# Moving the first norm's token factor behind the first projections, with GpSimd multiplying finished products in place

## The chip, the cores and the metric

The kernel runs on one core of a Trainium2 chip. The metric is device time in microseconds (us) of one execution, as the median over runs. TensorE (PE) does the matrix products, VectorE (DVE) and ScalarE (ACT) the elementwise work, GpSimd (POOL) some additions, and SyncE (SP) issues the weight loads.

## The reference

Two transformer blocks run one after the other on 256 tokens of width 1024, all in float32. The first block begins with

```python
h = rms_norm(x, attn_norm[l])
proj = h @ w_in[l]
(aq, ak, av, iq, ik, iw, bq, bf, bi, bg, cq, ckv, ckpe, gate_logits) = jnp.split(proj, split_pts, axis=-1)
```

with `rms_norm(x, g) = x * rsqrt(mean(x*x) + eps) * g`. The reciprocal root is one number for each token, the gain `g` one for each input feature. The slices of `proj` feed three branches: a sparse attention (`aq, ak, av`) whose keys are chosen by an indexer (`iq, ik, iw`: 8 heads, relu of the logits, weighted by `iw`, the best 64 keys), a gated linear recurrence (`bq, bf, bi, bg`), and a latent attention (`cq, ckv, ckpe`, each with a norm of its own and a second projection). Sigmoid gates (`gate_logits`) weigh the three results. A feed-forward layer closes the block; the second block is of the same kind with other attentions.

Since the token's factor is the same for all features of a token, `(x*g*r) @ w` equals `r * ((x*g) @ w)`.

## The kernel before

Activations lie transposed, feature on partition, as eight chunks (k = 0 to 7) of 128 features by 256 tokens. A float32 product is made of three passes: each weight tile is loaded into `raw` (two slots), rounded by ACT into `whi` (`split_high`, line 1193), and DVE writes the rest `wlo = raw - whi` (`split_low`, line 1573). The activations `hs` have a high and a low half in the same way. One block is 128 output features: eight chunks by three matmuls of 128x256, added up in one of four PSUM banks (`one_region` 687, `block_t` 693). A tile is one weight load, mostly two blocks, used in order 0 to 188. Tile 0 has the blocks kik (rope key and index key) and iq 0, tile 1 iq 1 and iq 2, tile 2 iq 3, tile 3 av and iw, tiles 4 to 10 ak, aq, cq, ckv and bf (fourteen blocks, projT_b 0 to 13), 11 and 12 bq, 13 and 14 bi, 15 and 16 bg, 17 to 20 and 24 to 31 the gates.

Each engine runs its own queue in order; all follow one list written by hand, `order_of_work` (line 189). There `5a` and `5b` are the two halves of tile 5 on PE and the reading of their blocks, `H6` the high split of tile 6 on ACT, `L6` its low split on DVE, and other names are steps of the branches. So on DVE the steps `top_a0` to `top_d1` (the choice of the best 64 keys) stand between the low splits of tiles 4 to 12.

The opening: ACT squares the eight chunks of x as they land, PE sums them with a matmul of ones into `area_t`, ACT makes `xr`, the token factor, by a logarithm and an exponential (`norm` 1338, `rms_factor` 1379). Then DVE forms `x * gain * xr` chunk by chunk (line 1761), ACT rounds it into the high half (`hs_high` 1325), DVE subtracts for the low half (`hs_low` 1720), and PE's `first_tile` (716) follows chunk by chunk with both blocks of tile 0 side by side. Until then PE multiplies ones to stay busy (`keep_warm` 734).

The loads of SP (line 633) wait until DVE has split what lies in the slot: tile g needs 2g-2 low halves. The first two tiles are cut otherwise (`pieces` 505): half (0,0) is kik out of slot 0, half (0,1) iq 0 and half (1,0) iq 1 out of slot 1, half (1,1) iq 2 and tile 2 iq 3 out of the second load of slot 0.

ACT copies most finished blocks of the first block from PSUM to SBUF (`BY_SCALAR`, 601; semaphore `copied`); kik is copied as two halves, and ACT issues two DMAs that double the keys (1269, 1270). POOL runs, in order, `chunk_resets`, `sum_latent_squares`, `clear_recurrence` and then the sums of later stages (2240 to 2243).

Of the kernel before, what the change touches and what calls it, by code (L numbers as in the profile page):

```python
# [188 lines left out]
def order_of_work():  # L189
# [132 lines left out]
def takes_t(s):  # L322
    return (s.startswith(("norm", "dsa_t", "mla_t", "fox_t", "sb_t", "hgrn_n"))
            or s in ("column4", "bias5", "mla_norm", "lev1", "lev2", "lev3", "lev4", "lev5", "lev6", "lev7"))
# [7 lines left out]
def build(nc, a, out_t):  # L332

    with ExitStack() as ctx:
# [35 lines left out]
        sq = at("sq", (KD, T), hs_off)  # L370
# [40 lines left out]
        bi = arena("bi", 19728, (NT, B_H * P))  # L411
        cq = arena("cq", 20752, (3, T))
# [167 lines left out]
        def late_gain(step, k):  # L580
# [22 lines left out]
                     for k in range(c)}  # L603
        LEFT_PSUM, counted = {}, {"copied": 0, "block_freed": 0}
        for n_ in range(N_BLOCKS):
            by = "copied" if n_ in BY_SCALAR else "block_freed"
            counted[by] += 1
            LEFT_PSUM[n_] = (by, counted[by])

# [8 lines left out]
        def _(sp):  # L618
# [34 lines left out]
            for g, (name, i, n, _) in enumerate(TILES):  # L653
# [14 lines left out]
                if g >= 2:  # L668
                    load(a[name][i], g % 2, n, 2 * g - 2)
# [13 lines left out]
        def _(pe):  # L683
# [67 lines left out]
            def factor_column():  # L751

                pe.wait_ge(S("factor_made"), 1)
                t = take_t("column4")
# [16 lines left out]
            def tile(g, part):  # L771
# [8 lines left out]
                if (g in HS_BEFORE or g in MS_BEFORE) and name != "w_fvl":  # L780
                    if part == 0:
# [42 lines left out]
                elif name == "w_fvl":  # L824
# [4 lines left out]
                    for half in (part,):  # L829
# [15 lines left out]
                        elif (i, half) == (1, 0):  # L845
                            factor_column()
# [64 lines left out]
            def have(*blocks):  # L911
                for n in blocks:
                    by, count = LEFT_PSUM[n]
# [84 lines left out]
            def step(name):  # L998
# [5 lines left out]
                elif name.startswith("bias"):  # L1004
                    bias_sums(int(name[4:]))
                    if name == "bias0":
                        keep_warm(BLOCKS["kik"], 6)
# [19 lines left out]
                elif name.startswith("dsa_s"):  # L1027
                    tt = int(name[5])
                    have(BLOCKS["projT_b"] + 4)
# [151 lines left out]
        def _(act):  # L1181
# [72 lines left out]
            def tile(g, part):  # L1254
# [4 lines left out]
                for n in ENDING.get(g, []):  # L1259
# [4 lines left out]
                    if n == BLOCKS["kik"]:  # L1264
# [60 lines left out]
            def hs_high(value_sem, value_base, src):  # L1325

                for k in range(KD):
                    act.wait_ge(S(value_sem), value_base + k + 1)
                    fn(hs[:, k, 0:T], src(k), ACT.Copy).then_inc(S("hs_hi"), 1)

# [7 lines left out]
            def norm(name):  # L1338
# [45 lines left out]
            def step(name):  # L1384
# [8 lines left out]
                elif name.startswith("idx"):  # L1393
                    tt, hg = int(name[3]), int(name[4])
                    act.wait_ge(S("a_full"), TURN_A[name] + 1)
                    if tt:
                        act.wait_ge(S("scored"), 1)
                    fn(relu_l[:, 4 * hg:4 * hg + 4, 0:keys(tt)], area_a[:, :, 0:keys(tt)], ACT.Relu,
                       scale=IDX_D ** -0.5 * IDX_H ** -0.5).then_inc(S("a_freed"), 1)
# [6 lines left out]
                elif name == "input_squares":  # L1406
                    act.wait_ge(S("copied"), LEFT_PSUM[BLOCKS["projT_b"] + 9][1])
# [36 lines left out]
                elif name == "decay_xa":  # L1444
                    act.wait_ge(S("copied"), LEFT_PSUM[BLOCKS["projT_b"] + 13][1])
# [21 lines left out]
                elif name == "hgrn_gate":  # L1467
                    load_set(SILUS)
                    act.wait_ge(S("copied"), LEFT_PSUM[BLOCKS["bg"] + 3][1])
# [8 lines left out]
                elif name.startswith("gate_sigmoid"):  # L1478
# [5 lines left out]
                    by, count = LEFT_PSUM[BLOCKS[last[0]] + last[1]]  # L1484
# [78 lines left out]
        def _(dve):  # L1563
# [18 lines left out]
            def read_block(n):  # L1582
# [36 lines left out]
                elif n - BLOCKS["avw"] in (0, 1):  # L1619
                    tt = n - BLOCKS["avw"]  # L1620
                    v.tensor_copy(av[:, tt, :], bank[:, 0:P])
                    v.tensor_copy(iw[:, tt, :], bank[:, P:AVW]).then_inc(S("block_freed"), 1)
# [14 lines left out]
                else:  # L1637
                    for name, buf, first in (("bi", bi, 0), ("kv_c", vc, 4)):
                        if n - BLOCKS[name] - first in (0, 1):
                            v.tensor_copy(buf[:, n - BLOCKS[name] - first, :], bank[:, :])\  # L1640
                                .then_inc(S("block_freed"), 1)
                            break
                    else:
                        raise AssertionError(n)
# [75 lines left out]
            def hs_low(name, k, src):  # L1720
                dve.wait_ge(S("hs_hi"), KD * HS_ORDER.index(name) + k + 1)
                v.tensor_tensor(hs[:, k, T:2 * T], src, hs[:, k, 0:T].bitcast(F32), ALU.subtract)\
                    .then_inc(S("hs_lo"), 1)
# [24 lines left out]
            def norm(name):  # L1748
# [3 lines left out]
                split_low(0, 0)  # L1752
                dve.wait_ge(S("t_freed"), TURN_T[name] + 1)
# [126 lines left out]
            def step(name):  # L1880
                if name in NORMS:
                    norm(name)
                elif name == "tables":
# [474 lines left out]
```

## Time and profile before

| what | us |
|---|---|
| median of 3 runs (1049.63 to 1050.15) | 1049.81 |
| the profiled execution | 1050.89 |
| its span, first to last instruction | 1049.1 |

The profiled execution is 1.08 us above the median, and 1.79 us of it lie around its span. A row of the timeline gives the start, the busy time, engine, line, operation, output and inputs, how many are merged, and in brackets the idle time of the engine before it and what ended that. Matmul rows overlap: a new 128x256 matmul starts every 0.11 us or so, though one is shown as 0.28 us long. Line 685 is the matmul helper and line 1183 the helper of ACT, so such rows are told apart by their tiles.

### The profile page before, as it was taken

What the parts mean: (1) busy time and instruction counts of PE and PEld (TensorE: products, weight loads), DVE (VectorE), ACT (ScalarE), POOL (GpSimd) and SP (SyncE); (2) the same over time, 40 slices, a digit from 0 to 9 for tenths busy, and PEclk for the clock granted to TensorE, in tenths of its full rate; (3) what the DMA queues carried; (4) which work ended last, traced back from release to release, by engine and by line L of the source; (5) the groups of instructions that cost most, each with busy time, mean ns of one, the idle gap of its engine ahead of it and who ended that gap; (6) DMA issues with size and microseconds to landing.
All of it is one profiled execution on the core that took longest, in us unless ns stands there. A gap on an engine that the chain in (4) does not pass through costs nothing.

```text
span 1049.1 us, 22214 instructions
## 1 busy us (share of the span) xinstructions
PE 1038.7 (99%) x8760; PEld 1011.4 (96%) x8760; DVE 745.9 (71%) x1098; ACT 579.9 (55%) x880; POOL 77.7 (7%) x92
## 2 busy tenths in 40 slices
PE   9999999999999999999999999999999999999998
PEld 7999998999999999999999999898899999999998
DVE  6899998747876666657666667668977876665666
ACT  4556755576565554556544445455666665454453
POOL 0000000002310000111000001041001300000110
PEclk9999999999999999999999999999999999999999
DMA  6456523345455554665655456555435555564663
GB/s 220 148 182 210 201 97 111 124 158 200 169 195 200 200 200 142 202 205 181 221 184 191 152 192 217 181 181 182 140 121 201 194 183 191 195 209 140 195 228 121
DMA packets 32444, 187.81 MB, mean 179 GB/s; under 512 B 3832, under 2 KB 7552, under 8 KB 14720
## 3 DMA queue, kind: packets, MB, share of 16 engines
q1 hardware_dynamic: 31472, 185.58, 50.9%
q0 software_dynamic: 416, 1.06, 0.4%
q8 instruction: 43, 0.70, 0.3%
q10 hardware_dynamic: 496, 0.33, 0.2%
q14 instruction: 17, 0.14, 0.0%
HBM read 184.98 MB, written 1.06 MB: 177 GB/s over the span
## 4 chain that ended last, share of the span: by engine, by line
PE 83%; DVE 8%; ACT 2%; issue 1%; DMA 1%; DVEq 0%; ACTq 0%
PE acc L685 79%; DVE wlo L1579 3%; PE area_a L685 3%; PE area_t L685 2%; ACT whi L1183 1%; DMA raw<-in_w_qk 1%; DVE score L1809 1%; PE area_t L951 1%; DVE work L1822 0%; DVE st L1820 0%; DVE mask L1784 0%; ACT he L1183 0%; DVE st L1769 0%; ACT L1213 0%; DVE qk L1611 0%
## 5 line engine op out<-in xcount | busy, mean ns | idle before, releaser
L685 PE MATMUL acc<-hs,whi 128*128 128x256 f32 x3584 | 618.1, 278 | 1.7 <-DVE wlo L1579 1.1
L685 PEld LDWEIGHTS acc<-hs,whi 128*128 128x128 f32 x3584 | 539.2, 187 | 8.5 <-issue 4.5
L685 PE MATMUL acc<-hs,wlo 128*128 128x256 f32 x1792 | 495.0, 276 | 0.0
L1183 ACT ACTIVATE whi<-raw 128x1024 fp32r<-128x1024 f32 (+3 forms) x379 | 357.1, 978 | 168.3 <-PE acc L685 114.5
L1579 DVE TENSOR_TENSOR wlo<-raw,whi 128x1024 fp32r<-128x1024 f32 (+4 forms) x259 | 276.8, 1109 | 96.6 <-ACT whi L1183 95.5
L685 PEld LDWEIGHTS acc<-hs,wlo 128*128 128x128 f32 x1792 | 335.6, 187 | 0.2
L685 PE MATMUL acc<-hid,whi 128*128 128x256 f32 x1056 | 180.1, 276 | 0.4 <-DVE wlo L1579 0.3
L685 PEld LDWEIGHTS acc<-hid,whi 128*128 128x128 f32 x1056 | 159.2, 188 | 0.8 <-DVE wlo L1579 0.8
L685 PE MATMUL acc<-hid,wlo 128*128 128x256 f32 x528 | 145.8, 276 | 0.0
L1667 DVE TENSOR_TENSOR wlo<-raw,whi 128x1024 fp32r<-128x1024 f32 x120 | 141.2, 1218 | 4.7 <-ACT whi L1183 4.7
L1680 DVE TENSOR_TENSOR hbuf<-acc,sbuf 128x256 f32<-128x256 f32 x66 | 28.0, 424 | 114.0 <-PE acc L685 110.6
L685 PEld LDWEIGHTS acc<-hid,wlo 128*128 128x128 f32 x528 | 99.1, 188 | 0.0
L1183 ACT ACTIVATE sbuf<-gbuf 128x256 f32<-128x256 f32 x66 | 27.5, 417 | 126.8 <-DVE gbuf L1673 126.8
L685 PE MATMUL acc<-ms,whi 128*128 128x256 f32 x256 | 44.3, 278 | 0.0
L685 PEld LDWEIGHTS acc<-ms,whi 128*128 128x128 f32 x256 | 38.6, 188 | 0.3
L685 PE MATMUL acc<-whi,hs 128*128 128x512 f32 (+1 forms) x128 | 37.6, 370 | 0.3 <-DVE wlo L1579 0.3
L2191 POOL TENSOR_TENSOR sq_sum<-sq_ring 128x256 f32<-128x256 f32 x5 | 5.0, 1000 | 433.1 <-ACT sq_ring L1183 433.1
L2191 POOL TENSOR_TENSOR sq_sum<-sq_sum,sq_ring 128x256 f32<-128x256 f32 x30 | 28.3, 943 | 116.1 <-ACT sq_ring L1183 116.1
L2179 POOL TENSOR_TENSOR mixed<-mixed,up 128x256 f32<-128x256 f32 x24 | 17.7, 770 | 241.5 <-DVE up L1609 241.5
L685 PE MATMUL acc<-ms,wlo 128*128 128x256 f32 x128 | 35.4, 276 | 0.0
L1183 ACT ACTIVATE hid<-hbuf 128x256 f32 (+1 forms) x66 | 26.6, 403 | 10.5 <-DVE hbuf L1680 10.5
L1697 DVE TENSOR_TENSOR hid<-hbuf,hid 128x256 f32 (+1 forms) x66 | 27.7, 419 | 2.9 <-ACT hid L1183 2.9
(316 smaller groups left out, 1028.2 us busy)
## 6 DMA issues: line engine op xcount, KB each, us to landing
raw<-in_w_gu SPq DMA_DIRECT2D x66, 1024.0 KB, 4.8
raw<-in_w_dn SPq DMA_DIRECT2D x48, 704.0 KB, 4.2
raw<-in_w_up SPq DMA_DIRECT2D x10, 1024.0 KB, 4.7
raw<-in_w_gates1b SPq DMA_DIRECT2D x8, 1024.0 KB, 4.8
raw<-in_w_out SPq DMA_DIRECT2D x8, 1024.0 KB, 4.8
raw<-in_w_qk SPq DMA_DIRECT2D x8, 1024.0 KB, 4.8
raw<-in_w_gates SPq DMA_DIRECT2D x8, 1024.0 KB, 4.7
raw<-in_w_projT_b SPq DMA_DIRECT2D x7, 1024.0 KB, 4.8
```

Source lines behind the costliest of these rows:

```text
L685: return nc.tensor.matmul(out, w, m, start=start, stop=stop, skip_group_check=True)
L951: m = nc.tensor.transpose(t[:, 512 * c + P * h:512 * c + P * (h + 1)], probs[:, h, P * c:P * (c + 1)], ident)
L1183: return nc.scalar.activation(out, in_, f, **kw)
L1579: m = v.tensor_tensor(to, src, hi.bitcast(F32), ALU.subtract)
L1667: v.tensor_tensor(wlo[:, 1 - j, c], raw[:, 1 - j, c], whi[:, 1 - j, c].bitcast(F32), ALU.subtract).then_inc(S("w_lo"), 1)
L1680: v.tensor_tensor(hbuf[:, j, :], acc[(n0 + 2 * j + 1) % 4][:, 0:T], sbuf[:, j, :], ALU.mult)\
L1697: v.tensor_tensor(hid[:, t - 1, T:2 * T], hbuf[:, 1 - j, :], hid[:, t - 1, 0:T].bitcast(F32), ALU.subtract).then_inc(S("hid_lo"), 1)
L1809: ins = v.scalar_tensor_tensor(sc, relu_l[:, i, 0:ks], iw[:, tt, h:h + 1], into, ALU.mult, ALU.add)
L2179: nc.gpsimd.tensor_tensor(mixed[:, k, :], mixed[:, k, :], up[:, u % 4, :], ALU.add)\
L2191: nc.gpsimd.tensor_tensor(sq_sum[:], before, sq_ring[:, k % 2, :], ALU.add)\
```

## The change

The gain alone goes into `hs`; nothing of the products waits for `xr`. ACT writes the high half straight from x with the gain as scale, and DVE the low half by one instruction a chunk (`first_low`). PE's opening does kik alone first and iq 0 after it. The token factor comes in later: POOL multiplies 43 finished blocks in SBUF by `xr` in place, after ACT's copy (semaphore `scaled`); av, iw and bi are multiplied by the factor as a column, one number a partition, as DVE reads them out of PSUM; the queries iq and aq are left unscaled, and the column goes into the scale of the relu and of the score instead. PE makes the columns by two small products (`column0`), DVE reads them. SP issues the two key DMAs, after POOL, in the place behind the load of tile 3. Tiles 2 and 3 are loaded after 1 and 3 low halves (before: 2 and 4). `bound0` and `mask1` stand between the two low halves of tile 1. Six warming products become two.

```diff
-    work("distances mask0 drel norm0 bias0 H1 L1")
-    work("0a 0b bound0 mask1 H2 L2")
-    work("1a 1b bias1 mask2 H3 L3")
+    work("distances mask0 drel norm0 bias0 H1 L1a bound0 mask1 L1b")
+    work("0a 0b H2 L2")
+    work("1a 1b mask2 column0 bias1 H3 L3")
...
+        SCALED = [BLOCKS[b] + k for b, ks in (("kik", range(1)), ("projT_b", (0, *range(5, 14))), ("bq", range(B_H)),
+                                              ("bg", range(4)), ("gates1a", range(8)), ("gates1b", range(16)))
+                  for k in ks]
...
-                    load(a[name][i], g % 2, n, 2 * g - 2)
+                    load(a[name][i], g % 2, n, {2: 1, 3: 3}.get(g, 2 * g - 2))
+                if g == 3:
+                    sp.wait_ge(S("scaled"), scaled_by(BLOCKS["kik"]))
+                    sp.dma_start(kpe[ROPE:P, :], kpe[0:ROPE, :]).then_inc(S("keys_doubled"), 16)
+                    sp.dma_start(ik[0:ROPE, :], ik[ROPE:P, :]).then_inc(S("keys_doubled"), 16)
...
+            def opening_tile():
+
+                for b in range(2):
+                    bank_free(b)
+                    half_ready(0, b)
+                    for k in range(KD):
+                        if b == 0:
+                            pe.wait_ge(S("hs_lo"), k + 1)
+                        c = (b * KD + k) * P
+                        m = one_region(acc[b], whi[:, 0, c:c + P], wlo[:, 0, c:c + P], hs[:, k, :],
+                                       k == 0, k == KD - 1)
+                    m.then_inc(S("block_done"), 1)
...
-                        keep_warm(BLOCKS["kik"], 6)
+                        keep_warm(BLOCKS["kik"], 2)
+                elif name == "column0":
+                    factor_column(name)
...
-                        act.wait_ge(S("copied"), LEFT_PSUM[n][1])
-                        act.dma_start(kpe[ROPE:P, :], kpe[0:ROPE, :]).then_inc(S("keys_doubled"), 16)
-                        act.dma_start(ik[0:ROPE, :], ik[ROPE:P, :]).then_inc(S("keys_doubled"), 16)
...
-                split_high(0, 0)
+                act.wait_ge(S("vec_loaded"), 16)
+                for k in range(KD):
+                    if k == KD // 2:
+                        split_high(0, 0)
+                    fn(hs[:, k, 0:T], x[:, k, :], ACT.Copy, scale=late_gain(name, k)).then_inc(S("hs_hi"), 1)
+                split_high(0, 1)
                 act.wait_ge(S("t_full"), TURN_T[name] + 1)
                 rms_factor(xr[:], area_t[:, 0, :], D, "t_freed")
-                split_high(0, 1)
-                hs_high("h_value", 0, lambda k: tmp[:, k % 4, :])
...
                 elif name == "input_squares":
-                    act.wait_ge(S("copied"), LEFT_PSUM[BLOCKS["projT_b"] + 9][1])
+                    act.wait_ge(S("scaled"), scaled_by(BLOCKS["projT_b"] + 9))
...
-                    v.tensor_copy(av[:, tt, :], bank[:, 0:P])
-                    v.tensor_copy(iw[:, tt, :], bank[:, P:AVW]).then_inc(S("block_freed"), 1)
+                    c = st[:, 106 + tt:107 + tt]
+                    v.tensor_scalar(av[:, tt, :], bank[:, 0:P], c, None, ALU.mult)
+                    v.tensor_scalar(iw[:, tt, :], bank[:, P:AVW], c, None, ALU.mult).then_inc(S("block_freed"), 1)
...
+            def first_low(k):
+                dve.wait_ge(S("hs_hi"), k + 1)
+                v.scalar_tensor_tensor(hs[:, k, T:2 * T], x[:, k, :], late_gain("norm0", k),
+                                       hs[:, k, 0:T].bitcast(F32), ALU.mult, ALU.subtract).then_inc(S("hs_lo"), 1)
...
                 dve.wait_ge(S("vec_loaded"), 16)
-                g = norm_of(name)
                 for k in range(KD):
-                    if k == 2:
-                        split_low(0, 1)
-                    if k >= 2:
-                        hs_low(name, k - 2, tmp[:, (k - 2) % 4, :])
-                    v.scalar_tensor_tensor(tmp[:, k % 4, :], x[:, k, :], vec[:, g + k:g + k + 1], xr[:],
-                                           ALU.mult, ALU.mult).then_inc(S("h_value"), 1)
-                for k in (KD - 2, KD - 1):
-                    hs_low(name, k, tmp[:, k % 4, :])
+                    if k == KD // 2:
+                        split_low(0, 0)
+                    first_low(k)
+                split_low(0, 1)
...
-            chunk_resets()
-            sum_latent_squares()
-            clear_recurrence()
+            def scale(n):
+
+                pool.wait_ge(S("copied"), LEFT_PSUM[n][1])
+                if n == BLOCKS["kik"]:
+                    pool.wait_ge(S("t_freed"), TURN_T["norm0"] + 1)
+                    nc.gpsimd.tensor_tensor(kpe[0:ROPE, :], kpe[0:ROPE, :], xr[0:ROPE, :], ALU.mult)
+                    nc.gpsimd.tensor_tensor(ik[ROPE:P, :], ik[ROPE:P, :], xr[ROPE:P, :], ALU.mult)\
+                        .then_inc(S("scaled"), 1)
+                else:
+                    nc.gpsimd.tensor_tensor(SUM_DEST[n], SUM_DEST[n], xr[:], ALU.mult).then_inc(S("scaled"), 1)
+
+            for n in SCALED:
+                if n == BLOCKS["projT_b"] + 5:
+                    chunk_resets()
+                scale(n)
+                if n == BLOCKS["projT_b"] + 9:
+                    sum_latent_squares()
+                elif n == BLOCKS["bq"] + 3:
+                    clear_recurrence()
```

Not shown: the readers of scaled blocks wait for `scaled` in place of `copied` (the scores of the sparse attention, `decay_xa`, `level_m0`, the gates' sigmoids), and `bi`, the relu and the score take the column in the same way as av.

## Rows read from the trace of the kernel before

**Rows 1.** The page: busy time of each engine, and the granted clock by fortieths.
```profile
PE 1038.7 (99%) x8760; PEld 1011.4 (96%) x8760; DVE 745.9 (71%) x1098; ACT 579.9 (55%) x880; POOL 77.7 (7%) x92
...
PEclk9999999999999999999999999999999999999999
```

**Rows 2.** Busy time by stretches: window, length, PE, PEld, DVE, ACT, POOL, clock, DMA.
```profile
42.40:92.90 50.50, 49.96 (x421) 48.45 (x421) 48.13 (x108) 27.46 (x42) 3.26 (x5) 1.00 0.54 183
92.90:122.00 29.10, 28.62 (x201) 26.32 (x200) 26.32 (x38) 22.83 (x28) 0.96 (x1) 1.00 0.52 182
165.00:240.00 75.00, 75.00 (x607) 71.16 (x606) 47.52 (x59) 45.80 (x74) 0.00 (x0) 1.00 0.38 132
```

**Rows 3.** Waits of PE from 27 to 300 us: total, times, longest.
```profile
PE area_a L685 <- DVE hk L1965: 0.5, 1, 0.5
...
PE acc L685 <- DVE wlo L1579: 0.3, 1, 0.3
```

**Rows 4.** Timeline of DVE, 42 to 93 us: low splits and the choice of keys.
```profile
67.25 2.36 DVE L1579 TENSOR_TENSOR wlo<-raw,whi 128x1024 fp32r<-128x1024 f32 x2
...
70.05 3.61 DVE L1809 SCALAR_TENSOR_TENSOR score<-relu_l,iw,score 128x256 f32<-128x256 f32 x7
73.69 2.36 DVE L1579 TENSOR_TENSOR wlo<-raw,whi 128x1024 fp32r<-128x1024 f32 x2
...
77.94 0.43 DVE L1820 MAX8 st<-work 128x8 f32<-128x256 f32 x1
...
79.91 2.36 DVE L1579 TENSOR_TENSOR wlo<-raw,whi 128x1024 fp32r<-128x1024 f32 x2
```

**Rows 5.** Timeline of the opening, all engines, in order of time.
```profile
7.74 2.06 ACT L1183 ACTIVATE sq<-x 128x256 f32<-128x256 f32 x6 [0.27 <-DMA x<-in_xT]
...
11.67 1.15 ACT L1183 ACTIVATE whi<-raw 128x512 fp32r<-128x512 f32 x2 [1.88 <-DMA raw<-in_w_projT_a]
...
12.73 0.46 ACT L1183 ACTIVATE xr<-area_t,epsb 128x256 f32<-128x256 f32 x1
12.86 1.29 DVE L1579 TENSOR_TENSOR wlo<-raw,whi 128x512 fp32r<-128x512 f32 x2 [2.23 <-ACT whi L1183]
...
13.54 1.04 ACT L1183 ACTIVATE whi<-raw 128x1024 fp32r<-128x1024 f32 x1
...
14.86 1.22 DVE L1579 TENSOR_TENSOR wlo<-raw,whi 128x1024 fp32r<-128x1024 f32 x1
...
16.11 0.33 SPq L635 DMA_DIRECT2D raw<-in_w_projT_a  x1
...
23.19 0.50 PE L685 MATMUL acc<-hs,whi 128*128 128x256 f32 x2 [0.65 <-DVE wlo L1579]
...
23.45 1.06 ACT L1183 ACTIVATE whi<-raw 128x1024 fp32r<-128x1024 f32 x1 [1.58 <-DMA raw<-in_w_projT_a]
...
24.55 1.22 DVE L1579 TENSOR_TENSOR wlo<-raw,whi 128x1024 fp32r<-128x1024 f32 x1 [1.41 <-ACT whi L1183]
```

**Rows 6.** Groups by line and shape up to 300 us: busy and mean ns, idle before.
```profile
L1183 ACT ACTIVATE hs<-x,vec 128x256 fp32r<-128x256 f32 x8 | 4.0, 503 | 6.3 <-DVE x L1594 6.3
...
L1761 DVE SCALAR_TENSOR_TENSOR tmp<-x,vec,xr 128x256 f32<-128x256 f32 x8 | 3.8, 479 | 0.0
```

**Rows 7.** Timeline of POOL: additions beside one-input and two-input work of DVE.
```profile
77.48 2.25 POOL L2207 TENSOR_TENSOR nsq<-nsq 128x256 f32<-128x256 f32 x3 [21.50 <-ACT nsq L1183]
...
272.64 0.92 POOL L2179 TENSOR_TENSOR mixed<-mixed,up 128x256 f32<-128x256 f32 x1
```

**Rows 8.** DVE beside those additions near 272 us: fastest, median, slowest ns; one alone.
```profile
L1735 DVE TENSOR_TENSOR ms<-mixed,ms x8: 411/412/955, 269.2 to 274.4; 128x256 fp32r<-128x256 f32 x8
...
272.88 0.95 DVE L1735 TENSOR_TENSOR ms<-mixed,ms 128x256 fp32r<-128x256 f32 x1
```

**Rows 9.** Timeline of ACT: copies of finished blocks, two of many.
```profile
67.46 0.39 ACT L1183 ACTIVATE cq<-acc 128x256 f32<-128x256 f32 x1 [0.44 <-PE acc L685]
...
72.90 0.38 ACT L1183 ACTIVATE ckv<-acc 128x256 f32<-128x256 f32 x1 [0.44 <-PE acc L685]
```

More of the change, by code:

```diff
@@ L323, in takes_t @@
     return (s.startswith(("norm", "dsa_t", "mla_t", "fox_t", "sb_t", "hgrn_n"))
-            or s in ("column4", "bias5", "mla_norm", "lev1", "lev2", "lev3", "lev4", "lev5", "lev6", "lev7"))
+            or s in ("column0", "column4", "bias5", "mla_norm", "lev1", "lev2", "lev3", "lev4", "lev5", "lev6", "lev7"))
 TURN_A, TURN_T = area_turns(takes_a), area_turns(takes_t)
@@ L411, in build @@
         bi = arena("bi", 19728, (NT, B_H * P))
+        sq = arena("sq", 17680, (KD, T))
         cq = arena("cq", 20752, (3, T))
@@ L608, in build, with scaled_by @@
             LEFT_PSUM[n_] = (by, counted[by])
+        def scaled_by(n):
+            return SCALED.index(n) + 1
         def freed_before(n):
@@ L749, in square_sums, with factor_column @@
                 m.then_inc(S("t_full"), 1)
-            def factor_column():
-                pe.wait_ge(S("factor_made"), 1)
-                t = take_t("column4")
+            def factor_column(step):
+                if step == "column4":
+                    pe.wait_ge(S("factor_made"), 1)
+                else:
+                    pe.wait_ge(S("con_loaded"), 16)
+                t = take_t(step)
                 for tt in range(NT):
@@ L780, in tile @@
                 if (g in HS_BEFORE or g in MS_BEFORE) and name != "w_fvl":
-                    if part == 0:
+                    if part == 0 and g == 0:
+                        opening_tile()
+                    elif part == 0:
                         first_tile(g, first_of[name][0])
@@ L845, in tile @@
                         elif (i, half) == (1, 0):
-                            factor_column()
+                            factor_column("column4")
                     if i == 0 and part:
@@ L912, in have @@
                 for n in blocks:
-                    by, count = LEFT_PSUM[n]
+                    by, count = ("scaled", scaled_by(n)) if n in SCALED else LEFT_PSUM[n]
                     pe.wait_ge(S(by), count)
@@ L1028, in step @@
                     tt = int(name[5])
-                    have(BLOCKS["projT_b"] + 4)
+                    have(BLOCKS["projT_b"], BLOCKS["projT_b"] + 4)
                     o = take(name)
@@ L1323, in down @@
                     tile(g, 1)
[L1325 to L1329, printed above, removed]
             def mixed_high(i, chunks):
@@ L1397, in step @@
                         act.wait_ge(S("scored"), 1)
+                    act.wait_ge(S("columns_scaled"), 1)
                     fn(relu_l[:, 4 * hg:4 * hg + 4, 0:keys(tt)], area_a[:, :, 0:keys(tt)], ACT.Relu,
-                       scale=IDX_D ** -0.5 * IDX_H ** -0.5).then_inc(S("a_freed"), 1)
+                       scale=st[:, 108 + tt:109 + tt]).then_inc(S("a_freed"), 1)
                 elif name.startswith("dsa_s"):
@@ L1483, in step @@
                         ("gates2", 8 * b + 7)
-                    by, count = LEFT_PSUM[BLOCKS[last[0]] + last[1]]
+                    n = BLOCKS[last[0]] + last[1]
+                    by, count = ("scaled", scaled_by(n)) if n in SCALED else LEFT_PSUM[n]
                     act.wait_ge(S(by), count)
@@ L1637, in read_block @@
                 else:
[L1638 to L1642, printed above, removed]
-                    else:
-                        raise AssertionError(n)
+                    tt = n - BLOCKS["bi"]
+                    if tt in (0, 1):
+                        v.tensor_scalar(bi[:, tt, :], bank[:, :], st[:, 106 + tt:107 + tt], None, ALU.mult)\
+                            .then_inc(S("block_freed"), 1)
+                    else:
+                        assert n - BLOCKS["kv_c"] in (4, 5)
+                        v.tensor_copy(vc[:, n - BLOCKS["kv_c"] - 4, :], bank[:, :]).then_inc(S("block_freed"), 1)
             def tile(g, part):
@@ L1718, in _, with factor_columns @@
             HS_ORDER = ("norm0", "norm1", "norm2", "norm4", "norm5", "norm6")
[L1720 to L1723, printed above, removed]
+            def first_low(k):
+                dve.wait_ge(S("hs_hi"), k + 1)
+                v.scalar_tensor_tensor(hs[:, k, T:2 * T], x[:, k, :], late_gain("norm0", k),
+                                       hs[:, k, 0:T].bitcast(F32), ALU.mult, ALU.subtract).then_inc(S("hs_lo"), 1)
+            def factor_columns():
+                dve.wait_ge(S("t_full"), TURN_T["column0"] + 1)
+                v.tensor_copy(st[:, 106:106 + NT], area_t[:, 0, 0:NT]).then_inc(S("t_freed"), 1)
+                dve.wait_ge(S("t_freed"), TURN_T["column0"] + 1)
+                v.tensor_scalar(st[:, 108:108 + NT], st[:, 106:106 + NT], IDX_D ** -0.5 * IDX_H ** -0.5, None, ALU.mult)
+                v.tensor_scalar(st[:, 110:110 + NT], st[:, 106:106 + NT], float(P) ** -0.5, None, ALU.mult)\
+                    .then_inc(S("columns_scaled"), 1)
+                dve.wait_ge(S("columns_scaled"), 1)
             def late_low(n):
@@ L1882, in step @@
                     norm(name)
+                elif name == "column0":
+                    factor_columns()
                 elif name == "tables":
```

12 lines of the change are left out of this document (5 added, 7 removed).

## The prediction

> **What bounds the kernel now.** I read the page first. PE is busy for 99% of the span, DVE for 71%, POOL for 7%, and the granted clock is full in every fortieth [rows 1]. So time is won only where PE has nothing to do, or where it does what need not be done. The waits of PE after 27 us are few [rows 3]; what is left is the opening, where the first product on real activations comes behind the low split that ends at 16.08, and a second hole of 0.65 us follows before 23.19 [rows 5].
>
> Then I read the busy time by stretches, since the change hands work to POOL that DVE could feel. From 42 to 93 us PE is busy for 49.96 of 50.50 us and DVE for 48.13 [rows 2]. These two run side by side with no room on either. DVE's timeline shows why: the choice of the best keys (scores, maxima) stands between the low splits of the weights [rows 4]. The 0.3 us for which PE waits on a low split [rows 3] is tile 10, behind the split of 79.91. The reader is to see that in this stretch a microsecond more on DVE is a microsecond more on PE. From 165 to 240 us DVE has 27 of 75 us free [rows 2].
>
> **The opening, removed and added.** Now the order is: squares, sum, `xr` (12.73 to 13.6), then per chunk multiply, round, subtract, with the low split of iq 0 between them (14.86 to 16.08) [rows 5]. Afterwards ACT needs no factor. From the last square at 9.80: four gain copies, 0.50 each [rows 6], to 11.80; the high split of kik, 1.15, to 12.95; four more copies to 14.95; the split of iq 0, 1.04, to 16.0; `xr`, two times 0.45, to 16.9; the split of iq 1, 1.04, to 17.95. `xr` is later than before, but nobody of the opening waits for it.
>
> DVE: the low split of kik takes 1.29 and ends at 14.3. Its four last chunk instructions have three operands like line 1761, 0.48 each [rows 6], so they end at 16.2; the low split of iq 0, 1.22, at 17.45; that of iq 1, behind its high half, at 19.2. DVE gives up eight multiplications of 0.48 in all.
>
> PE: a block is 24 matmuls at 0.114, 2.74 us. Kik runs from 14.4 to 17.15 (its last chunk is ready at 16.2), iq 0 waits to 17.55 and ends at 20.3, iq 1 follows at once and ends at 23.05. Before, iq 1 ran from 23.19 to 25.93 [rows 5]. So PE is ahead by 2.9 us there.
>
> The next block, iq 2, needs the second load of slot 0. It was issued at 16.11, when iq 0's low half was done; ACT got it at 23.45, 7.3 us later, and waited 1.58 us for it [rows 5]. It may now go out when kik's half is done, at 14.3, so 1.8 us earlier. If it takes as long again, it lands at 21.65; high split 1.06, low split 1.22 and two handovers give 24.05, against 25.93 before. **The opening gives 1.9 us**: the load decides, not PE. The bounds are 0 (the loads queued ahead of it finish no sooner, so it lands at 23.4 as before) and 2.9 (it lands by 20.6). I take 1.9, the shift of its issue.
>
> The rest of the opening is small. Four fewer warming products take nothing from the path: two end ahead of 14.4, and the pause of 0.65 us before 23.19 left the clock full [rows 1, 5]. The two key DMAs leave ACT and stand on SP behind the load of tile 3; the next load on SP, tile 4, waits for low halves that come later than the keys, so nothing is held up, and if it were, tile 4's low split only opens the stretch at 42.4 us [rows 2]. `column0` is two small products on PE, under 0.2 us, and about 0.5 us on DVE, behind a step in which DVE waits for ACT anyway (1.41 idle ahead of 24.55, [rows 5], and more such until 42 us). `mask1` is only moved. Scaling av, iw and bi while reading them costs what the copy did; the column as a scale of the relu may add 0.1 us.
>
> **The 43 products on POOL.** One addition of 128x256 takes POOL 0.74 to 0.75 us [rows 7]: 43 are 32 us on an engine that has them. A block comes every 2.74 us, so POOL keeps up. Of its steps that stand in the same queue, the clearing of the recurrence waits for DVE's sums of the decays, late in the stretch of 93 to 122 us, and holds the four products of bg, which nobody needs so early; the sums of the latent squares are later by one product, and the factor that needs them has several microseconds. ACT waits for one product, 0.75 us, ahead of `input_squares`, and the high split of tile 10 behind it is still ahead of DVE's turn.
>
> What costs is DVE. At 77.48 POOL's three additions ran beside maxima, which read one tensor in SBUF: 0.43 for each maximum and 0.75 for each addition, no loss [rows 4, 7]. Near 272 us, where DVE reads two tensors in SBUF, its instruction took 0.95 instead of 0.41 and POOL's 0.92 [rows 7, 8]: each waits for the other, and DVE loses **0.54 us a meeting**. Low splits and scores read two. Up to tile 12 eleven products fall into the stretch without room: ak, three cq, two ckv, four bf, one bq. Their copies end at 67.85 or 73.28, say [rows 9], beside a low split and the scores [rows 4]; bf falls beside maxima. The price of a meeting lies between 0 and 0.54, the number between 0 and 11. I take six meetings (ak, cq, ckv) at the full price, since the next DVE instruction follows at once there: 3.2 us. Behind tile 12 DVE has some idle time (26.32 busy of 29.10, [rows 2]) and I add 0.2 us, for the four products of bg that POOL releases just where PE waits 0.5 us for `hk` [rows 3]. Products of gates1b cost nothing, by DVE's free time from 165 to 240.
>
> The Trainium skill, page "SBUF — State Buffer", section "Who interferes with whom", has it that a two-input VectorE instruction and a GpSimd instruction that reads SBUF exclude each other, and that the loser waits for the whole of the other. By that a meeting costs up to POOL's whole 0.74 us and six of them 4.4, which would make the sum +2.7 us; the row with 0.54 decides here.
>
> **The sum.** -1.9 + 3.2 + 0.2 = +1.5 us. Against the profiled execution (1050.89, of which 1.79 lie around the span) that is 1052.4; this execution is 1.08 above the median of 1049.81, so the forecast for the median is 1051.3. About 0.2%, 2.1 us, is what a measurement of this kernel can tell from no change, so this counts as no difference.
>
> **The rivals.**
>
> A, the forecast: the opening's gain is eaten by DVE meeting POOL. For it speak the 0.95 us and the missing room from 42 to 93. Its own range goes from four meetings and the largest gain (2.2 + 0.2 - 2.9 = -0.5) to eight meetings (4.3 + 0.2 - 1.2 = +3.3): 1049.3 to 1053.1. Chance 0.45.
>
> B, few meetings: the products fall beside maxima and gaps, as at 77.48, or DVE's delays are taken up between steps; one or two cost something. Then the opening stands: -2.9 + 0.5 = -2.4, 1047.4; with the load at 1.9 and no meeting, 1047.9. Against it: seven of the eleven arrive where DVE has two-input work. Chance 0.25.
>
> C, all eleven meet, one mechanism in one place, DVE's key choice between tiles 5 and 12: 11 x 0.54 = 5.9, and 5.9 + 0.2 - 1.9 = +4.2, 1054.0. From eight meetings on (4.3 + 0.2 - 1.9 = +2.6) the kernel is measurably slower. For it: a delayed DVE meets products that it would have missed. Against it: four of the eleven now lie beside maxima. Chance 0.18.
>
> D, the change doesn't open the kernel earlier: the second load of slot 0 lands at 23.4 as before, since a megabyte of constants is queued ahead of it, and PE waits at iq 2 for what it gained. Then 0 + 3.2 + 0.2 = +3.4, 1053.2. For it: that load took 7.3 us behind them. Chance 0.12.
>
> **How the numbers follow.** A gives 0.02 to faster, 0.30 to no difference and 0.13 to slower (its range ends above 1051.9); B 0.18 faster and 0.07 same; C 0.01 same and 0.17 slower; D 0.04 same and 0.08 slower. Together: faster 0.20, same 0.42, slower 0.38. The likeliest is A, 1051.3. The range for 8 in 10 goes from 1047.2, just below B, to 1054.4, just above C; what lies outside is the rest of B (larger gain than 2.9) and of C (more than eleven meetings, or costs in the recurrence).
>
> **What would show it.** In the profile of the changed kernel: the first real matmul at about 14.4, kik alone, a wait of 0.4 us before iq 0; the second load of slot 0 issued at 14.3, and PE waiting about 1 us for a low split before iq 2, which starts at 24.05. If iq 2 starts at 23.1, the load was no bound; if at 25.9, D holds. Low splits, scores and scans of 42 to 93 us that take 0.5 us longer than now, five to seven of them, show A; PE's waits for low splits at tiles 9 to 12 should then add up to about 3 us instead of 0.3. If DVE's instructions keep their length, B holds and A is wrong. POOL should show 44 multiplications at 0.75 to 1.3 us, and no engine should wait for one longer than 1 us. A granted clock below full in the opening would be something that no row here shows.

## The result and the profile after

The changed kernel takes **1055.44 us** (median of 6 runs, 1054.79 to 1056.12) against 1049.81 before: a ratio of 1.0052, 95% interval 1.0042 to 1.0063. It is slower by 5.6 us. The forecast was no difference (1051.3), and the time lies above its range. The profiled execution took 1056.12 us, 1.8 of them around its span of 1054.3; before, the span was 1049.1, so the trace has 5.2 of the difference.

The page, beside [rows 1]: POOL has 49 us more work, DVE 12 us more, and PE is as busy as ever, which says nothing yet.

```profile
PE 1039.5 (99%) x8756; PEld 1011.7 (96%) x8756; DVE 757.7 (72%) x1093; ACT 580.8 (55%) x880; POOL 127.0 (12%) x136
```

The waits of PE from 27 to 300 us, beside [rows 3] (total, times, longest). Waits for low splits grow from 0.3 to 3.5 us, those for `qn` (queries of the latent attention that ACT copies out of the accumulators) from 1.3 to 2.2, those for `hk` (keys of the recurrence, which DVE multiplies in place) from 0.5 to 1.2.

```profile
PE acc L696 <- DVE wlo L1606: 3.5, 4, 1.2
PE acc L696 <- ACT qn L1214: 2.2, 1, 2.2
PE area_a L696 <- DVE hk L1998: 1.2, 1, 1.2
PE area_a L696 <- ACT relu_l L1214: 0.7, 1, 0.7
PE area_a L696 <- ACT qpe L1214: 0.5, 1, 0.5
```

The busy time by stretches of the changed kernel, beside [rows 2]: from 42 to 93 us DVE is as busy as before and PE has lost 2.5 us. In the third stretch, which the prediction leaves out, DVE works 40.88 of 43 us and PE is busy for 1.0 us less than before (39.81 against 40.80). In the fourth the granted clock is no longer full.

```profile
42.40:92.90 50.50, 47.47 (x400) 46.31 (x399) 48.21 (x105) 25.70 (x40) 13.96 (x16) 1.00 0.53 179
92.90:122.00 29.10, 28.42 (x199) 26.15 (x198) 27.40 (x35) 21.10 (x25) 7.17 (x6) 1.00 0.53 188
122.00:165.00 43.00, 39.81 (x336) 38.73 (x335) 40.88 (x49) 21.78 (x43) 12.26 (x12) 1.00 0.36 126
165.00:240.00 75.00, 73.76 (x575) 69.66 (x576) 52.19 (x60) 46.79 (x79) 16.50 (x14) 0.98 0.35 120
```

The same third stretch before the change:

```profile
122.00:165.00 43.00, 40.80 (x348) 40.15 (x348) 39.30 (x49) 23.84 (x50) 0.00 (x0) 1.00 0.37 126
```

Stretches of the clock shift against each other, so I took eight products of PE that both kernels have and compared their starts (from PE's timeline, us). A negative shift is a start earlier than before. The last columns are kernels of the experiments below, as shifts against before: e1 without products, e2 with the early and e3 with the late ones alone, e8 and e9 with all of them at other times.

| PE starts | before | after | shift | e1 | e2 | e3 | e8 | e9 |
|---|---|---|---|---|---|---|---|---|
| bias sums, end of the opening | 28.80 | 26.49 | -2.3 | -2.4 | -2.4 | -2.1 | -2.0 | -2.8 |
| index scores idx11 | 51.31 | 49.58 | -1.7 | -1.8 | -1.8 | -1.6 | -1.4 | -2.2 |
| latent norm | 86.81 | 87.61 | +0.8 | -1.9 | +0.7 | -1.6 | -1.5 | -2.3 |
| rope of the key | 98.57 | 100.34 | +1.8 | -1.9 | +1.7 | -1.6 | -0.2 | -1.4 |
| first level, lev0 | 121.60 | 124.14 | +2.5 | -1.9 | +1.7 | -0.9 | -0.2 | -1.4 |
| transposes dsa_t0 | 151.66 | 155.26 | +3.6 | -1.9 | +1.7 | +0.2 | -0.2 | -1.4 |
| rope of the queries | 164.41 | 170.15 | +5.7 | -1.8 | +1.7 | +2.3 | -0.1 | -1.4 |
| transposes mla_t0 | 196.51 | 202.25 | +5.7 | -1.8 | +1.7 | +2.3 | +0.8 | -1.0 |

So the opening brings 2.3 us, of which 0.6 are lost again up to idx11, where PE waits 0.7 us for the relu (0.3 before). Then 3.5 us are lost up to the rope of the key, 0.8 up to lev0, 1.1 up to dsa_t0, and 2.1 at one place between 157 and 170 us. From there to 600 us the distance stays; that the spans differ by 5.2 and not by 5.7 is due to losses of the profile of before near 724 and 984 us, which e1, e2 and e3 don't have either. The first row also varies by itself: in the profiles here that have the early load it lies between -2.0 and -2.8.

**The opening**, beside [rows 5]. The second load of slot 0 goes out at 14.08 instead of 16.11, ACT has its data at 20.86 instead of 23.45, and iq 2 starts at 23.23, where before iq 1 had only begun at 23.19. PE still waits 0.65 us for that low split, and ACT 3.83 for the data: the load is the bound.

```profile
14.11 0.50 PE L696 MATMUL acc<-hs,whi 128*128 128x256 f32 x2 [0.32 <-DVE wlo L1606]
...
14.08 0.33 SPq L642 DMA_DIRECT2D raw<-in_w_projT_a  x1
...
20.86 1.06 ACT L1214 ACTIVATE whi<-raw 128x1024 fp32r<-128x1024 f32 x1 [3.83 <-DMA raw<-in_w_projT_a]
...
23.23 0.50 PE L696 MATMUL acc<-hs,whi 128*128 128x256 f32 x2 [0.65 <-DVE wlo L1606]
```

**The meetings.** Products of POOL and the instructions of DVE beside them (POOL's timeline, then DVE's). The pair of low splits takes 2.90 instead of the 2.36 of [rows 4], and the product that came while one was running takes 1.46 or 1.19 instead of 0.74. The products of bg meet `hk`, which takes 1.91 for four instructions; e1 below has 1.14 there. Behind that, two products of gates1a meet two more instructions of DVE with two inputs, 1.07 and 1.23 instead of 0.69 and 0.68 in e1.

```profile
66.39 1.46 POOL L2282 TENSOR_TENSOR cq<-cq,xr 128x256 f32<-128x256 f32 x1 [1.97 <-ACT cq L1214]
...
74.55 1.19 POOL L2282 TENSOR_TENSOR ckv<-ckv,xr 128x256 f32<-128x256 f32 x1 [1.98 <-ACT ckv L1214]
...
121.80 1.62 POOL L2282 TENSOR_TENSOR bg<-bg,xr 128x256 f32<-128x256 f32 x2
...
149.47 2.85 POOL L2282 TENSOR_TENSOR gates<-gates,xr 128x256 f32<-128x256 f32 x2 [8.32 <-ACT gates L1214]
```

```profile
66.03 2.90 DVE L1606 TENSOR_TENSOR wlo<-raw,whi 128x1024 fp32r<-128x1024 f32 x2
...
73.93 2.90 DVE L1606 TENSOR_TENSOR wlo<-raw,whi 128x1024 fp32r<-128x1024 f32 x2
...
122.18 1.91 DVE L1998 TENSOR_SCALAR hk<-hk,st 128x256 f32<-128x256 f32 x4
...
150.64 1.07 DVE L1908 TENSOR_TENSOR he<-he,hk 128x512 f32<-128x512 f32 x1
151.64 1.23 DVE L1909 TENSOR_TENSOR he<-he,bq 128x512 f32<-128x512 f32 x1
```

**The last 2.1 us.** The blocks of tile 22 need accumulators that ACT empties (`qn`). ACT does that behind its exponentials, these behind DVE's sparse scores. DVE starts these 4.5 us later than before (159.54 against 155.00), and PE, at the products that they read (155.76 against 152.10), is only 3.7 later. PE pauses for 2.21 us (1.27 before), and in this profile the products behind the pause run at a granted clock of 0.50, the lower of TensorE's two levels (1.2 of 2.4 GHz). A pair that takes 0.39 elsewhere takes 0.63; the block takes 3.9 us instead of 2.3, while the wait for `qpe` behind it falls from 0.9 to 0.5. 0.9 + 1.6 - 0.4 = 2.1. The DVE rows, before and after, then PE's of the changed kernel:

```profile
155.00 1.22 DVE L1900 SCALAR_TENSOR_TENSOR d_sc<-area_a,bias 128x1024 f32<-128x1024 f32 x1
```

```profile
159.54 1.27 DVE L1933 SCALAR_TENSOR_TENSOR d_sc<-area_a,st,bias 128x1024 f32<-128x1024 f32 x1
```

```profile
165.76 0.79 PE L696 MATMUL acc<-cqs,whi 128*128 128x256 f32 x2 [2.21 <-ACT qn L1214]
166.35 0.41 PE L696 MATMUL acc<-cqs,wlo 128*128 128x256 f32 x1
166.57 0.63 PE L696 MATMUL acc<-cqs,whi 128*128 128x256 f32 x2
```

The windows of that place in the changed kernel (the figure behind POOL's is the granted clock):

```profile
164.00:166.00 2.00, 0.24 (x1) 0.24 (x2) 1.85 (x3) 2.00 (x9) 0.00 (x0) 0.94 0.00 0
166.00:168.00 2.00, 2.00 (x10) 2.00 (x11) 1.97 (x3) 2.00 (x3) 0.00 (x0) 0.50 0.03 8
168.00:170.00 2.00, 1.67 (x10) 1.46 (x8) 2.00 (x3) 0.97 (x4) 0.00 (x0) 0.71 0.00 0
```

### The profile page after: what moved, and what is told of

It reads as the page before. It is cut to its first block, busy times and chain, and to the rows that moved or that the text cites. A ratio compares the mean times of both kernels' runs of the same rounds, so it can differ in the third digit from the quotient of the medians.

```text
span 1054.3 us, 22250 instructions
## 1 busy us (share of the span) xinstructions
PE 1039.5 (99%) x8756; PEld 1011.7 (96%) x8756; DVE 757.7 (72%) x1093; ACT 580.8 (55%) x880; POOL 127.0 (12%) x136
## 4 chain that ended last, share of the span: by engine, by line
PE 79%; DVE 12%; ACT 2%; issue 1%; DMA 1%; DVEq 0%; ACTq 0%
PE acc L696 75%; DVE wlo L1606 5%; PE area_a L696 2%; PE area_t L696 1%; ACT whi L1214 1%; DMA raw<-in_w_qk 1%; DVE score L1840 1%; DVE work L1853 1%; PE area_t L980 1%; DVE st L1851 1%; ACT he L1214 0%; DVE h L2014 0%; DVE he L1908 0%; DVE st L1800 0%; DVE he L1882 0%
## 5 line engine op out<-in xcount | busy, mean ns | idle before, releaser
L1606 DVE TENSOR_TENSOR wlo<-raw,whi 128x1024 fp32r<-128x1024 f32 (+4 forms) x259 | 283.8, 1136 | 94.9 <-ACT whi L1214 93.9
L2282 POOL TENSOR_TENSOR gates<-gates,xr 128x256 f32<-128x256 f32 x24 | 26.4, 1108 | 92.7 <-ACT gates L1214 92.6
```

The costliest lines, as they stand in the source:

```text
L1606: m = v.tensor_tensor(to, src, hi.bitcast(F32), ALU.subtract)
L2282: nc.gpsimd.tensor_tensor(SUM_DEST[n], SUM_DEST[n], xr[:], ALU.mult).then_inc(S("scaled"), 1)
```

## The experiments

The theory: the products meet DVE instructions and hold them up, at a price that is paid wherever DVE's next result is waited for; the opening's gain stands. The rivals: the longer way through POOL's queue and its semaphores, or the new order of the opening, is what costs.

**e1, no products; e2, only the early ones; e3, only the late ones; e4, memsets instead.** The edit, with the condition True in e1 and e4, "n is bg or later" in e2, "n is ahead of bg" in e3; in e4 the memset takes the whole unused tile and waits for the one before it:

```diff
                 pool.wait_ge(S("copied"), LEFT_PSUM[n][1])
+                if CONDITION:
+                    if n == BLOCKS["kik"]:
+                        pool.wait_ge(S("t_freed"), TURN_T["norm0"] + 1)
+                    i = SCALED.index(n)
+                    nc.gpsimd.memset(tmp[:, 0, i:i + 1], 1.0).then_inc(S("scaled"), 1)
-                if n == BLOCKS["kik"]:
+                elif n == BLOCKS["kik"]:
```

> The changed kernel with its 43 GpSimd multiplications left out (the first norm's factor is missing from the copied products; each one is replaced by a one-column memset of an unused tile that signals in its place, so that all waits and the earlier load stay). Theory, the products hold up VectorE operations that they overlap: all that came behind the opening goes, and the opening's -2.2 us stands: 1055.4 - 7.9 = 1047.5 us (1046.8 to 1048.5). Rival, the consumers wait for the longer way ScalarE, GpSimd, semaphore and the keys' doubled transfers on SyncE: the way stays, only the 0.7 us of each product goes from it, 1052 us or more. Rival, the new order of the opening itself is what costs later: about 1055 us.

Measured: 1048.13 us, ratio to before 0.9982 (0.9973 to 0.9991). The way through POOL is all there and costs nothing; the shift of -1.8 or -1.9 holds from idx11 on. Both rivals fall. PE's waits from 27 to 300 us are those of before:

```profile
PE acc L696 <- ACT qn L1214: 1.3, 1, 1.3
PE area_a L696 <- ACT qpe L1214: 0.9, 1, 0.9
PE area_a L696 <- ACT relu_l L1214: 0.7, 1, 0.7
PE area_a L696 <- DVE hk L1998: 0.5, 1, 0.5
PE acc L696 <- DVE wlo L1606: 0.2, 1, 0.2
```

> The changed kernel with the products of bg, gates1a and gates1b alone left out (28 of 43; the gates lack the factor). Theory, each stretch pays for its own meetings: the 3.9 us that came behind tile 12 go (0.8 up to lev0, 1.1 up to dsa_t0, 2.1 at the wait for qn), the 4.0 us of tiles 5 to 12 stay: 1051.5 us (1050.8 to 1052.3). Rival, what showed behind tile 12 is the delay of tiles 5 to 12 collected later by VectorE's queue: 1053.5 to 1055.4 us.

Measured: 1051.74 us, ratio 1.0017 (1.0008 to 1.0027). The early products cost 1051.74 - 1048.13 = 3.6 us, and nothing of it is collected later: its shift is +1.7 from the rope of the key on.

> The changed kernel with the products of kik, ak, cq, ckv, bf and bq left out (15 of 43), those of bg, gates1a and gates1b kept. Theory, each stretch pays for its own: 1047.5 + 3.9 = 1051.4 us (1050.5 to 1052.3), and the wait for qn is again near 2 us with a slow clock behind it. Rival, the late part only shows because VectorE came late out of tiles 5 to 12: 1047.5 to 1049.5 us, with a wait for qn near the 1.3 us of before.

Measured: 1051.69 us, ratio 1.0013 (1.0004 to 1.0022). The late products cost 3.6 us too, and the shifts go up in the same three steps as in the whole change (0.7, 1.1, 2.1), with a wait for `qn` of 2.2 us. With e1, 1048.13 + 3.61 + 3.56 = 1055.30, against 1055.44 measured for the whole: the two halves add up. Of its eleven executions six have a mean granted clock of 0.998 (1051.4 to 1052.6 us), the others 0.999 or 1.000 (1050.7 to 1051.7): so the clock falls in some executions and not in others; that it falls behind the pause is shown by the profiles alone.

> Each of the 43 products replaced by a memset of 128x1024 of an unused tile (0.95 us each by rows 8's memset, longer than the 0.74 us of a product; the factor is missing from the copied products): GpSimd is as busy, but only writes. Theory, it is the products' two operands that are read while VectorE reads two that make VectorE wait: as without products, 1047.5 us (1046.8 to 1048.5), and no low split longer than 1.25 us. Rival, any GpSimd access of that length holds VectorE: 1055 us or more.

Measured: 1053.70 us, ratio 1.0032 (1.0021 to 1.0042); the profiled execution took 1052.08. Neither theory nor rival gave this time, and the trace says why. (The expectation's 0.95 us are those of POOL's memset of `resetc`, 128x1024, at 54.84 us before the change; rows 8 hold no memset.) Beside a low split, with two inputs, a memset costs nothing:

```profile
66.08 0.96 POOL L2282 MEMSET tmp<- 128x1024 f32 x1 [1.76 <-ACT cq L1214]
...
65.35 2.36 DVE L1606 TENSOR_TENSOR wlo<-raw,whi 128x1024 fp32r<-128x1024 f32 x2
```

but the four tensor_scalars of `hk`, with one input in SBUF, and the four memsets in the places of bg shut each other out in turn: 3.92 us for `hk` instead of 1.14 in e1, a wait of PE for it of 3.3 us, and the shift goes from -0.9 to +1.9 there.

```profile
119.15 4.16 POOL L2282 MEMSET tmp<- 128x1024 f32 x4
...
119.54 3.92 DVE L1998 TENSOR_SCALAR hk<-hk,st 128x256 f32<-128x256 f32 x4
...
PE area_a L696 <- DVE hk L1998: 3.3, 1, 3.3
```

So there are two kinds of meeting: two inputs against POOL's reading, and a tensor_scalar in SBUF against a product (bg) or a memset (here) of POOL. The Trainium skill, page "SBUF — State Buffer", section "Who interferes with whom", has both: a VectorE instruction with two SBUF inputs contends with a GpSimd instruction that reads SBUF and not with one that only writes, and a tensor_scalar can enter a mode that uses both ports, and then the two engines exclude each other altogether. The rows agree with both. The one low split that is longer in e4 (1.75) stands beside the sums of the latent squares, which read. Six of its eight executions have a mean clock of 0.998 and took 1052.9 to 1054.5; the profiled one, at 1.000, doesn't show where the clock fell in these.

**e5, the loads as before.**

```diff
-                    load(a[name][i], g % 2, n, {2: 1, 3: 3}.get(g, 2 * g - 2))
+                    load(a[name][i], g % 2, n, 2 * g - 2)
```

> The changed kernel with the two loads of tiles 2 and 3 waiting for both splits of their slot again, as before the change; all else kept. Theory, the load of slot 0 sets the opening: it is issued when the second low split of the first tile ends (16.8 us instead of 14.1), the high split that waits for it moves from 20.9 to about 23.5 us, the gain of 2.2 us at the first bias sums is gone (0 to +0.5 us against before), and the time is 1057.5 us (1056.8 to 1058.3). Rival, the gain came from the shorter norm and not from the load: 1055.4 us.

Measured: 1057.64 us, ratio 1.0074 (1.0061 to 1.0087). The load goes out at 16.74, ACT has the data at 22.87, and iq 2 starts at 25.24, 2.0 us later than in the changed kernel; the bias sums start at 28.44, 0.4 ahead of before. So 2.0 of the 2.3 us come from the load.

```profile
16.74 0.33 SPq L642 DMA_DIRECT2D raw<-in_w_projT_a  x1
...
25.24 0.51 PE L696 MATMUL acc<-hs,whi 128*128 128x256 f32 x2 [2.71 <-DVE wlo L1606]
```

This profile also shows, by chance, the pause of 2.21 us for `qn` with a clock of 1.00 throughout: there the shift goes up by 0.9 us between dsa_t0 and the rope of the queries (5.5 to 6.5) instead of 2.1.

**e6 and e10, TensorE kept busy in the pause.** A step of its own, ahead of the second half of tile 22 in e6 (four products) and ahead of the tile in e10 (six):

```diff
-    work("22a 22b level_x6 level_m6 rope_q")
+    work("wait_qn 22a 22b level_x6 level_m6 rope_q")
...
+                if name == "wait_qn":
+                    pe.wait_ge(S("a_freed"), TURN_A["rope_q"])
+                    for _ in range(6):
+                        mm(area_a[:, 0, :], ones_row[:, 0:P], ones_row[:], True, True)
```

> The changed kernel with four matmuls on constants between the halves of tile 22, into a part of the accumulators that is free there (their results are not used), so that TensorE is busy for most of its 2.2 us wait for qn. Theory, the pause lets TensorE's clock fall to 1.2 GHz for the block behind it: the granted clock stays at 1.00 between 164 and 170 us, the block takes 2.3 us instead of 3.9, the wait for qpe behind it grows from 0.5 to 0.9, and the time is 1055.4 - 1.1 = 1054.3 us. Rival, the block is slow for another reason (VectorE and ScalarE at work beside it): 1055.4 us and the same slow block.

Measured: 1056.86 us, ratio 1.0074 (1.0055 to 1.0093). It decided nothing: the pause stands ahead of the tile, so the products came behind it, at the low clock (2.84 us for the four). I had placed them by the names of the steps instead of by PE's timeline.

> The changed kernel with six matmuls on constants ahead of tile 22, into accumulators that are free there (results not used): this time in the 2.2 us pause itself, which stands ahead of the tile and not between its halves. Theory, the pause lets the clock fall in most executions: with the pause filled it stays at 1.00 from 164 to 170 us, the block behind takes 2.3 us instead of 3.9 and qpe's wait grows from 0.5 to 0.9: 1055.4 - 1.1 = 1054.3 us (1053.8 to 1055.0), and every execution has a mean clock of 0.999 or more where most of the changed kernel's have 0.998. Rival, the fall has nothing to do with the pause: 1055.4 us, with most executions at 0.998.

Measured: 1055.08 us, ratio 1.0040 (1.0026 to 1.0054), a little above what was expected: 0.4 us below the changed kernel by the medians, 1.3 by the ratios, whose intervals overlap. What the trace shows is plainer. The clock stays full, the rope of the queries starts at 168.77 instead of 170.15, and all five executions have a mean clock of 0.999 or 1.000, where five of the six of the changed kernel have 0.998.

```profile
164.00:166.00 2.00, 2.00 (x16) 1.90 (x15) 1.81 (x4) 2.00 (x10) 0.00 (x0) 1.00 0.03 8
166.00:168.00 2.00, 1.98 (x18) 1.78 (x16) 2.00 (x2) 2.00 (x4) 0.00 (x0) 1.00 0.00 0
```

**e7, e8, e9: all 43 products, at other times.** Waits on POOL alone, and in e8 and e9 ACT's latent squares one step later. In e7 only the line for bg; e8 adds those for ak, for cq and for the sums; e9 the others:

```diff
-    work("8a 8b input_squares top_b1 H10 L10")
+    work("8a 8b top_b1 H10 input_squares L10")
...
             for n in SCALED:
+                if n == BLOCKS["bq"]:
+                    pool.wait_ge(S("w_lo"), 30)
+                elif n == BLOCKS["bq"] + 2:
+                    pool.wait_ge(S("decay_u"), 1)
+                elif n == BLOCKS["bg"]:
+                    pool.wait_ge(S("w_lo"), 50)
+                elif n == BLOCKS["gates1b"]:
+                    pool.wait_ge(S("w_lo"), 58)
+                if n == BLOCKS["projT_b"]:
+                    pool.wait_ge(S("mask_made"), 6)
-                if n == BLOCKS["projT_b"] + 5:
+                elif n == BLOCKS["projT_b"] + 5:
                     chunk_resets()
+                    pool.wait_ge(S("w_lo"), 20)
...
                 pool.wait_ge(S("mla_squares"), 1)
+                pool.wait_ge(S("w_lo"), 22)
```

> The changed kernel, whole, with one wait more on GpSimd: the products of bg and of gates1a start only when the low splits of tile 24 are done (about 175 us), where VectorE has room. Theory, a meeting costs only where VectorE's next result is waited for: the 3.6 us of the late products go, although all 43 are still made: 1051.7 us (1051.2 to 1052.4), as with bg, gates1a and gates1b left out. Rival, a product that meets VectorE costs wherever it stands: 1054.5 to 1055.5 us.

Measured: 1052.48 us, ratio 1.0025 (1.0015 to 1.0034): 3.0 us come back without leaving out one product. It is 0.8 above what was expected, since between 184 and 196 us the shift goes up by 0.9: the twelve held products keep VectorE back there, and the first of gates1b then meets a low split. This wait takes out bg and gates1a together.

> As the one before, and GpSimd also waits before ak (until the masks are made), before cq and ckv (until the low splits of tile 9 are done, so that their five products run beside the first 16 maxima) and before the sums of the latent squares (until those of tile 10 are done); the squares are moved behind the next high split on ScalarE. Theory, maxima read one operand and meet nothing: of the 3.6 us of the early products those of bq (1.0) and a part of bf (0.3) stay: 1048.1 + 1.3 = 1049.4 us (1048.6 to 1050.5). Rival, the later squares make the latent norm late and TensorE waits for it: 1050.6 us or more.

Measured: 1050.66 us, ratio 1.0005 (0.9996 to 1.0014): no difference from before. It is 1.3 above what was expected, where the rival had put it, but not for the rival's reason: at the latent norm the shift is -1.5, as it was at idx11, so TensorE doesn't wait for it. The five products of cq and ckv beside the maxima cost nothing, 0.74 us each and 0.42 for a maximum; what is left are 1.3 between the latent norm and the rope of the key, where bf and bq meet low splits, and 0.9 at 184 to 196 us (the two rises of its column in the table).

```profile
74.66 2.14 POOL L2283 TENSOR_TENSOR cq<-cq,xr 128x256 f32<-128x256 f32 x3 [19.45 <-ACT ckv L1214]
76.75 1.43 POOL L2283 TENSOR_TENSOR ckv<-ckv,xr 128x256 f32<-128x256 f32 x2
...
74.50 0.42 DVE L1851 MAX8 st<-score 128x8 f32<-128x256 f32 x1
```

> As with all products held, and three waits more on GpSimd: the first two products of bq start when the low splits of tile 14 are done (VectorE then waits 1.5 us for ScalarE), the other two when the decay's tensor_scalars are done (VectorE then reads accumulators, not SBUF), and those of gates1b when the low splits of tile 28 are done. Theory: the 0.9 us that came at 184 to 196 us by the gates1b products beside tile 26's low splits goes, and of bq's 1.3 us about 1.1: 1050.7 - 0.9 - 1.1 = 1048.7 us (1048.0 to 1049.6), faster than before by 0.1%. Rival, what is left lies in the way of the waits and not in the meetings: 1050 us or more.

Measured: 1049.87 us against 1050.15 of before in the same runs, ratio 0.9997 (0.9988 to 1.0006): no difference from before, so no version here that makes all 43 products beats it. It is 1.2 above what was expected: of the 1.3 us before the rope of the key I had put 1.1 down to bq, but with bq moved 0.9 stay, and two products of bf meet low splits there; and of the 0.9 behind 184 us 0.4 stay, so not all of that was gates1b.

## Why the prediction was wrong

**The step that failed is the one sentence "behind tile 12".** It gave 0.2 us for bg and nothing for gates1b, and the eight products of gates1a got no term at all. The measured cost behind tile 12 is 3.6 us (e3 against e1; 3.7 by the changed kernel against e2). The windows that it uses stop at 122 us and begin again at 165. Between them DVE was busy for 39.30 of 43.00 us before the change, 91% against 95% in the stretch from 42 to 93 that I did cost, and what fell between them was taken to be free. What the runs showed in its place: 0.7 to 0.8 us at bg by `hk`; 1.1 up to dsa_t0; and 2.1 at `qn`, where DVE's lateness reached PE through ACT and, in most executions, the lower clock was added. Behind lev0 the later meetings of bg lengthen DVE's instructions by 0.9 us and those of gates1a by 2.6 (against e1), so both are likely to have a part in the 1.1 and the 2.1, which no run divides between them.

- **The opening** (-1.9 forecast). The load was the bound, as written: issue 14.08 (forecast 14.3), data 20.86 (21.65), iq 2 at 23.23 (24.05). The gain was 2.3 us at the bias sums. Of it 0.6 went up to the wait for the relu, which had no term; a part of that are the reads of av and iw, now 0.34 and 0.22 us each instead of 0.28 and 0.15, which I had put at nothing. e1 has 1.9 at the end, so the size came out partly by luck. Rival D fell: the load lands 2.6 us earlier; e5 shows what it is worth.
- **The price of a meeting** (0.54 forecast) held for a full meeting: 0.53 to 0.56 beside nearly all low splits, with 0.37 beside one score and 0.41 beside one low split as the smaller ones. The Trainium skill's rule, page "SBUF — State Buffer", section "Who interferes with whom", would have let DVE wait for up to all of POOL's 0.74. What I missed is the second kind: a tensor_scalar with one input in SBUF is held up too. I priced only instructions that read two tensors; `hk` lost 0.8 us beside bg.
- **Tiles 5 to 12** (+3.2 forecast): 3.6 by e2 against e1. The size is near by luck, as the makeup is not the forecast one. Of the six meetings put at the full price three had a smaller one (ak 0.33, cq 0 0.27, cq 2 0.37), 2.6 us in all, and bf and bq, which I had beside maxima or left out, cost: 0.53 for one bf, and 1.0 us for bq, between the latent norm and the rope of the key.
- **gates1b** cost nothing in the changed kernel, as forecast: eight instructions of DVE are longer by 0.5 us each beside its products, and yet the shift is constant from 170 us on. That is no property of the stretch: in e7 and e8, where the held products delay VectorE just ahead of it, 0.9 us are lost there, and holding gates1b back (e9) leaves 0.4.
- **Rival C**, with a time near the measured one, is not what happened: the second half of the loss lies where C has nothing.
- **What would show it.** PE's waits for low splits at tiles 9, 10 and 12 came to 3.0 us (about 3 forecast), with 0.5 more at tile 20. POOL's products took up to 2.9 us, not 1.3 (the longest, of bq, stood beside five DVE instructions in a row, none of them longer than in e1); and ACT waited 1.3 us for one, not under 1.
- **The range** ended at 1054.4 because the same missing term bounded the bad side: with 3.6 in the place of 0.2 the sum is -1.9 + 3.2 + 3.6 = +4.9, 1054.7, and the measured +5.6 has 0.4 more in tiles 5 to 12; the remaining 0.3 are about the spread of the medians of before (1049.81 to 1050.15).

## What to carry to other kernels

Work handed to GpSimd is paid by VectorE wherever both touch SBUF in one of the two ways above, so read VectorE's room in every stretch where the new work lands, without a gap, before calling any of it free. Moving such work in time, beside maxima, accumulator reads or real idle time, costs a wait on GpSimd's queue for each group moved (seven in e9, and one moved step of ScalarE) and here brought back 5.6 of 7.3 us (e9 and e1 against the changed kernel). A lost microsecond is counted where TensorE waits, and it can arrive there through a third engine's queue.

## What the runs showed of the hardware

A pause of TensorE of 2.2 us was followed by a granted clock of 0.50 in the profile of the changed kernel and not in that of e5, with the same pause; by the mean clocks it fell in five of six executions of the changed kernel and in six of e3's eleven. The pauses of 1.3 us before the change, in e1 and in e2 left it at 1.00, and so did one of 3.3 us in the profile of e4. What decides it, the runs don't show. Where it fell, the block behind took 1.6 us longer and about 1.1 of it reached the end. GpSimd's memsets, which I had taken for harmless, made four tensor_scalars of VectorE take 3.92 us instead of 1.14.
